# Grouped-query projection as three rounded products, head sums one tile ahead, gate products spread over the last tiles

### Which function is being tuned?

```python
D_MODEL, SEQ, DEC_SEQ, DEPTH, PAST_LEN = 1024, 128, 1024, 2, 128
GQA_HEADS, GQA_KV_HEADS, GQA_HD = 4, 2, 64

def rmsnorm(x, g):
    xf = x.astype(jnp.float32)
    y = xf * lax.rsqrt(jnp.mean(xf * xf, axis=-1, keepdims=True) + EPS)
    return (y * g.astype(jnp.float32)).astype(x.dtype)

def mixer(h, lp, layer_idx, ctx):
    z = h @ lp['w_in']                      # (n, 1024) @ (1024, P_IN)
    (m_cq, m_ckv, m_kr, m_gate, g_q, g_k, g_v, g_gate,
     d_q, d_k, d_v, d_gate, hy_in, hy_gate) = jnp.split(z, ...)
    ...
    gq = rmsnorm(g_q.reshape(b, n, GQA_HEADS, GQA_HD), lp['gqa_q_norm'])
    gk = rmsnorm(g_k.reshape(b, n, GQA_KV_HEADS, GQA_HD), lp['gqa_k_norm'])
    gv = g_v.reshape(b, n, GQA_KV_HEADS, GQA_HD)
    ...
    if ctx is not None:                     # sample tokens: rotary, and the cache ahead of them
        gq, gk = axial_rope(gq, row, col), axial_rope(gk, row, col)
    ...
    o_gqa = gqa_blocks(gq, k_g, v_g)        # softmax(q k^T / 8) v
    ...
    o = concat([..., o_gqa * jax.nn.silu(g_gate), ...])
    return o @ lp['w_out'], state
```

### Which lines change?

The GQA projection of tiles 2 to 8 is done in `gqa_project`: three fp32r products (rounded tokens by rounded weights, rounded tokens by rest of the weights, rest of the tokens by rounded weights). ScalarE rounds the weights at the tail of the latent attention and each token tile in the stage; VectorE makes the rests. Tiles are projected one further ahead: TensorE takes `parts_turned(i - 1)` and then tile i + 2. VectorE makes the head sums of tile i + 1 before it normalises tile i. The gate products stand in another order, with (0, 1), (1, 0) and (1, 1) ahead of the last three `parts_turned` within the loop.

```diff
--- before.py
+++ after.py
@@ -127,6 +127,11 @@
 ROPE_GQA = OT + 4 * TOK
 GAINS = ROPE_GQA + NT * 128
 ROPE_DIFF = (DQ + 128, SPLIT + 2 * 896)
+GQA_SPLIT = 2
+GQA_GATES = ((0, 0), (0, 1), (1, 0), (1, 1), (0, 2), (1, 2))
+GQA_W_HIGH = KB
+GQA_H_HIGH = (KB + 4096, TH["gqa"] + 1024)
+GQA_H_LOW = ((SPLIT + 2 * 896, SPLIT + 2 * 896 + 512), (TH["gqa"] + 2048, OT + 4 * TOK + 1792))
 CKEY_DIFF = SPLIT + 2 * 896 + NT * 128
 CKEY = {"gqa": GAINS + 384, "diff0": CKEY_DIFF, "diff1": CKEY_DIFF}
 ROT = CKEY_DIFF + 128
@@ -377,6 +382,11 @@
         w_low = pieces_of("w_low", [(W0 + part * 2048, WC) for part in range(4)], 4)
         o_high = pieces_of("o_high", [(HT + KD * WC + slot * D, P) for slot in range(3)], KD)
         o_low = pieces_of("o_low", [(SGH + TT * GW + slot * D, P) for slot in range(3)], KD)
+
+        gqa_w_high = pieces_of("gqa_w_high", [(GQA_W_HIGH + part * 2048, WC) for part in range(2)], 4)
+        gqa_w_low = pieces_of("gqa_w_low", [(W0 + part * 2048, WC) for part in range(2)], 4)
+        gqa_h_high = pieces_of("gqa_h_high", [(off, P) for off in GQA_H_HIGH], KD)
+        gqa_h_low = [pieces_of(f"gqa_h_low{slot}_", [(off, P) for off in offs], 4) for slot, offs in enumerate(GQA_H_LOW)]
 
         def at(off, *shape, parts=P, base=0):
 
@@ -829,6 +839,20 @@
                                   k == 0, k == KD - 1)
                     last.then_inc(*K.done(job))
 
+                def gqa_project(t, banks):
+
+                    for part in range(2):
+                        pe.wait_ge(*S.at("gqa_w_low", part))
+                    pe.wait_ge(*S.at("gqa_h_low", t))
+                    ps = claim(("proj", "gqa", t), banks)
+                    for k in range(KD):
+                        wh, wl = (w[k // 4][:, k % 4, :] for w in (gqa_w_high, gqa_w_low))
+                        hh, hl = gqa_h_high[t % 2][:, k, :], gqa_h_low[t % 2][k // 4][:, k % 4, :]
+                        mm(ps[:, :], hh, wh, k == 0, False)
+                        mm(ps[:, :], hh, wl, False, False)
+                        last = mm(ps[:, :], hl, wh, False, k == KD - 1)
+                    last.then_inc(*K.done(("proj", "gqa", t)))
+
                 def gate(grp, c, c0, f, i, banks):
 
                     weights(c)
@@ -1251,21 +1275,26 @@
                     vg = "gqa_gate" if grp == "gqa" else "diff_vg"
                     vg0, f = (0, 0) if grp == "gqa" else (GW, int(grp[4]))
                     gate(grp[:4], vg, vg0, f, 0, K.next())
+                    if grp == "gqa":
+                        gqa_project(GQA_SPLIT, K.next())
                     for i in range(1, TT + 1):
-                        if i == TT:
+                        if grp == "gqa" and i >= 7:
+                            gate("gqa", "gqa_gate", 0, *GQA_GATES[i - 6], K.next())
+                        elif i == TT:
                             gate(grp[:4], vg, vg0, f, 1, K.next())
                         parts_turned(grp, i - 1)
-                        t = i + AHEAD[grp] - 1
+                        t = i + GQA_SPLIT if grp == "gqa" else i + AHEAD[grp] - 1
                         if t < TT and grp == "gqa":
-                            project(grp, "proj", t, grp, 0, 512, K.next())
+                            gqa_project(t, K.next())
                         elif t < TT:
                             diff_project(grp, t, K.next())
                         elif t == TT and grp == "diff0":
                             prompt_values()
-                    gate(grp[:4], vg, vg0, f, 2, K.next())
                     if grp == "gqa":
-                        for i in range(3):
-                            gate("gqa", "gqa_gate", 0, 1, i, K.next())
+                        for f, i in GQA_GATES[4:]:
+                            gate("gqa", "gqa_gate", 0, f, i, K.next())
+                    else:
+                        gate(grp[:4], vg, vg0, f, 2, K.next())
                     parts_turned(grp, TT)
                     if grp != "diff1":
                         pe.wait_ge(*S.at(f"{grp[:4]}_values"))
@@ -1521,6 +1550,21 @@
                             exps(g)
                         if late(grp, g):
                             take(g - 2, 0)
+                        if grp == "mla" and len(units) + 1 <= g < len(units) + 3:
+                            gqa_round_weights(g - len(units) - 1)
+
+                def gqa_round_weights(part):
+
+                    act.wait_ge(*S.at(f"weights{SLOT['gqa', 0]}_loaded", ("gqa", 0)))
+                    act.wait_ge(*S.at("scores", ("mla", len(UNITS["mla"]) - 1)))
+                    nc.scalar.copy(gqa_w_high[part][:, :, :], W[:, SLOT["gqa", 0], 4 * part:4 * part + 4, :]
+                                   ).then_inc(*S.up("gqa_w_high", part))
+
+                def gqa_round_tokens(t):
+
+                    if t >= GQA_SPLIT + 2:
+                        act.wait_ge(*K.full(("proj", "gqa", t - 2)))
+                    nc.scalar.copy(gqa_h_high[t % 2][:, :, :], hT[:, :, t * P:(t + 1) * P]).then_inc(*S.up("gqa_h_high", t))
 
                 def out_square(t, half):
 
@@ -1706,7 +1750,9 @@
                             nc.scalar.copy(k_parts[0:96, :, kt * P:(kt + 1) * P],
                                            B(job, parts=96).rearrange("p (a n) -> p a n", a=4)).then_inc(*K.drained(job))
 
-                    order = six if grp == "gqa" else [(int(grp[4]), i) for i in range(3)]
+                    order = GQA_GATES if grp == "gqa" else [(int(grp[4]), i) for i in range(3)]
+                    if grp == "gqa":
+                        gqa_round_tokens(GQA_SPLIT)
                     for i in range(TT + 1):
                         if i < TT:
                             job, z = ("proj", grp, i), ZB + (i % 2) * WC
@@ -1719,13 +1765,17 @@
                             if grp == "gqa":
                                 ins = nc.scalar.copy(at(VV + key_tile(i) * GW, P), B(job)[:, 384:512])
                             ins.then_inc(*K.drained(job))
+                        if grp == "gqa" and i + GQA_SPLIT + 1 < TT:
+                            gqa_round_tokens(i + GQA_SPLIT + 1)
                         if i == 0:
                             gate_tanh(grp[:4], *order[0], order)
+                        if grp == "gqa" and i >= 7:
+                            gate_tanh("gqa", *order[i - 6], order)
                         if i >= 1:
                             parts_turned(i - 1)
                     if grp == "diff0":
                         keep_prompt_values()
-                    for f, i in order[1:]:
+                    for f, i in order[4 if grp == "gqa" else 1:]:
                         gate_tanh(grp[:4], f, i, order)
                     parts_turned(TT)
                     if grp == "diff0":
@@ -2297,12 +2347,36 @@
                         nc.vector.scalar_tensor_tensor(ql, q, scale, qh.bitcast(F32), ALU.mult, ALU.subtract)
                     tt(kd[:, :, 2, :], k, kd[:, :, 0, :].bitcast(F32), ALU.subtract).then_inc(*S.up("split", (grp, t)))
 
+                def head_sums(i):
+
+                    v.wait_ge(*K.emptied(("proj", "gqa", i)))
+                    z, r6 = ZB + (i % 2) * WC, st[:, 8 * (i % 2):8 * (i % 2) + 6]
+                    link(tt(at(SQ, 384), at(z, 384), at(z, 384), ALU.mult))
+                    link(nc.vector.tensor_reduce(r6, at(SQ, 6, 64), AX.X, ALU.add))
+                    nc.vector.tensor_scalar(r6, r6, 1.0 / 64, EPS, ALU.mult, ALU.add).then_inc(*S.up("variance", ("heads", i)))
+
+                def gqa_weights_rest(part):
+
+                    v.wait_ge(*S.at("gqa_w_high", part))
+                    v.wait_ge(*K.full(("proj", "gqa", GQA_SPLIT - 1)))
+                    tt(gqa_w_low[part][:, :, :], W[:, SLOT["gqa", 0], 4 * part:4 * part + 4, :],
+                       gqa_w_high[part][:, :, :].bitcast(F32), ALU.subtract).then_inc(*S.up("gqa_w_low", part))
+
+                def gqa_tokens_rest(t):
+
+                    v.wait_ge(*S.at("gqa_h_high", t))
+                    for part in range(2):
+                        ks = slice(4 * part, 4 * part + 4)
+                        last = tt(gqa_h_low[t % 2][part][:, :, :], hT[:, ks, t * P:(t + 1) * P],
+                                  gqa_h_high[t % 2][:, ks, :].bitcast(F32), ALU.subtract)
+                    last.then_inc(*S.up("gqa_h_low", t))
+
                 for grp, nh, n in (("gqa", 6, 64), ("diff0", 8, 32), ("diff1", 8, 32)):
                     if grp != "diff1":
                         v.wait_ge(*S.at(f"{grp[:4]}_params"))
                     if grp != "gqa":
                         v.wait_ge(*S.at("diff_rope", int(grp[4])))
-                    order = six if grp == "gqa" else [(int(grp[4]), i) for i in range(3)]
+                    order = GQA_GATES if grp == "gqa" else [(int(grp[4]), i) for i in range(3)]
                     og = OT + (2 if grp == "gqa" else 4) * TOK
                     if grp == "diff0":
 
@@ -2311,6 +2385,11 @@
```

(19 more changed lines are left out.)

### What did one profiled run look like?

The page is one execution under the profiler, slowest core; times in us unless marked ns, Lnnn a source line. Parts: engine busy times, 40 slices in busy tenths (PEclk is TensorE's granted clock), DMA queues, the critical chain, the costliest instruction groups (busy, mean ns, idle before and its releaser), DMA issues. The chain is left out here.

```text
span 2412.5 us, 36410 instructions
## 1 busy us (share of the span) xinstructions
PE 2256.2 (94%) x14536; PEld 1595.1 (66%) x14536; DVE 1307.9 (54%) x2454; ACT 942.1 (39%) x1939; POOL 264.2 (11%) x410
## 2 busy tenths in 40 slices
PE   6999999899999998989999999999999999889898
PEld 4656765685477776764766577657855777768657
DVE  3642764564656466583546246555645654855842
ACT  2322113453155265373224221135521652744721
POOL 0410001000100011011315000010011000110213
PEclk9999999899999999999999999999999999999999
DMA  7600100100020000113276001001001100002022
GB/s 237 244 36 29 57 18 1 54 1 15 3 76 1 4 4 7 37 36 126 85 238 236 31 1 57 18 9 46 1 15 37 42 1 7 1 7 72 2 87 88
DMA packets 75039, 124.93 MB, mean 52 GB/s; under 512 B 25778, under 2 KB 38962, under 8 KB 73332
## 3 DMA queue, kind: packets, MB, share of 16 engines
q1 hardware_dynamic: 73816, 121.64, 14.6%
q10 hardware_dynamic: 1056, 0.96, 0.2%
HBM read 105.38 MB, written 17.20 MB: 51 GB/s over the span
## 5 line engine op out<-in xcount | busy, mean ns | idle before, releaser
L666 PE MATMUL psum<-arena 128*32 128x128 f32 (+9 forms) x9392 | 1486.3, 389 | 57.3 <-issue 12.9
L666 PEld LDWEIGHTS psum<-arena 128*32 128x32 f32 (+3 forms) x9392 | 924.7, 150 | 544.5 <-issue 410.5
L670 PE MATMUL psum<-ident,arena 128*128 128x128 f32 (+1 forms) x2248 | 334.9, 279 | 71.6 <-ACT arena L1586 34.4
L1767 DVE TENSOR_TENSOR arena<-arena 128x256 f32<-128x256 f32 (+10 forms) x710 | 320.6, 496 | 146.7 <-ACT arena L1462 42.6
L670 PEld LDWEIGHTS psum<-ident,arena 128*128 128x128 f32 (+1 forms) x2248 | 253.7, 140 | 157.9 <-issue 105.4
L666 PE MATMUL psum<-k_parts,q_parts 96*128 96x384 f32 (+2 forms) x1000 | 269.6, 365 | 16.0 <-ACT arena L1497 4.7
L2061 DVE TENSOR_REDUCE st<-psum 128x1 f32<-128x1152 f32 (+1 forms) x144 | 177.8, 1236 | 55.2 <-PE psum L666 54.9
L2156 DVE TENSOR_REDUCE st<-psum 128x1 f32<-128x1152 f32 (+1 forms) x144 | 174.0, 1235 | 51.3 <-PE psum L666 51.0
L666 PEld LDWEIGHTS psum<-k_parts,q_parts 96*128 96x128 f32 (+1 forms) x1000 | 169.9, 192 | 34.1 <-issue 16.8
L1767 DVE TENSOR_TENSOR arena<-psum,arena 128x512 f32<-128x512 f32 (+2 forms) x104 | 57.2, 564 | 235.4 <-PE psum L666 235.4
L1497 ACT ACTIVATE arena<-psum,st 128x1152 f32<-128x1152 f32 (+1 forms) x144 | 162.4, 1128 | 53.8 <-DVE st L2061 46.3
(11 more groups left out here) (148 smaller groups left out, 1693.8 us busy)
## 6 DMA issues: line engine op xcount, KB each, us to landing
arena<-in_ada_w SPq DMA_DIRECT2D x12, 2048.0 KB, 9.1
arena<-in_w_in SPq DMA_DIRECT2D x10, 2048.0 KB, 8.8
arena<-in_x SPq DMA_DIRECT2D x18, 512.0 KB, 5.6
out_xs<-arena SPq DMA_DIRECT2D x18, 512.0 KB, 2.6
arena<-out_xs SPq DMA_DIRECT2D x18, 512.0 KB, 5.7
arena<-in_w_out SPq DMA_DIRECT2D x4, 2048.0 KB, 7.8
spectrum_kept<-arena SPq DMA_DIRECT2D x2, 2304.0 KB, 8.4
arena<-spectrum_kept SPq DMA_DIRECT2D x2, 2304.0 KB, 8.7
```

The lines of the kernel that those rows point to most:

```text
L666: return nc.tensor.matmul(out, lhsT, rhs, start=start, stop=stop)
L670: return nc.tensor.transpose(out, src, ident[0:n, 0:n])
L1767: return nc.vector.tensor_tensor(out, a, b, op)
```

### How long did it take before?

| | before |
|---|---|
| median of 3 runs | 2408.9 us |
| profiled execution | 2414.31 us, span 2412.5 us |
| mean granted TensorE clock | 0.986 |
| TensorE (PE) busy | 2256.2 us, 94% |
| VectorE (DVE) busy | 1307.9 us, 54% |
| ScalarE (ACT) busy | 942.1 us, 39% |
| GpSimd (POOL) busy | 264.2 us, 11% |

### What did the forecast say?

TensorE was taken as the bound where the change acts, but a ring of waits would outweigh its 20 us saving: about +18.5 us a layer, +37 us in two layers, giving 2446 us, with 8 chances in 10 for 2428 to 2460.

### What happened to the run time?

Slower: a run takes 2.8% more time than it did.

The changed kernel takes 2475.24 us (median of 4 runs, 2472.28 to 2477.96) against 2409.18 us before, measured beside it: ratio 1.0275, 95% interval 1.0263 to 1.0287. It is slower by 66 us, where 37 us were forecast.

The account below looks back on a forecast made before the run.

Parts of the forecast that it names:

- a ring of waits: GQA loop: from one projection's end to the next's start, waits through all engines take 5.6 us; a tile takes 11.1 us.
- 24 rounded products take 5.5 us: GQA projection on TensorE: products every 0.23 us, 1.4 us less for each of 7 tiles in 2 layers.
- The five longer intervals between projections: GQA loop, tiles 3 to 8: five intervals of 11.1 us against some 7.8, +16 us a layer.
- The start of the stage: First rounded projection waits some 2 us for the rest of the weights, the next one more: +9 us.
- 1.4 us for each of the last products: End of the GQA projections: a saving of 1.4 us each, set against the +16 and +9 us.
- the forecast 18.5 us a layer: GQA stage: +16 us and +9 us, less the last products' saving, leave about +18.5 us a layer.
- The gate products: GQA stage: spreading them comes after the last projection, so it fills none of the gaps; no size given.
- The way to the other side: GQA loop: ScalarE and VectorE run ahead, TensorE stays busy, 20 us saved, 2389 us; faster by over 0.2%: 0.08.

### Why was the prediction wrong?

**Main cause: a ring of waits, rightly foreseen.** The change makes TensorE wait for VectorE ahead of each rounded projection: 4.66 us with no product running, where the kernel before kept it busy in the loop. The prediction said that the new order closes a ring through all engines: TensorE's next projection waits for the rest of its tokens, that stands on VectorE behind the head sums of the tile before, these wait for ScalarE's copy, and this copy stands behind a rounding and the copies of transposes that start only when the last projection ends. The trace shows each link in this order and 5.7 us from the end of one projection to the start of the next, where 5.6 us were reckoned. Two kernels show that it is the cause. With the rest of the tokens made ahead of the head sums, and not one instruction more or less, the kernel took 2413.6 us instead of 2475.2. With the head sums made in the turn of their own tile, and not one tile ahead, it took 2407.8 us. The kernel before takes 2408.9 us.

**The step that failed: 24 rounded products take 5.5 us.** That is their time at the full clock, 0.23 us each, taken from an output product in which TensorE never waits. Behind each wait of 4.2 to 4.7 us TensorE was granted half of its clock, the level of 1.2 GHz, and 8 to 13 products came 0.43 us apart. A projection took 7.1 to 8.3 us, and a tile 12.8 to 14.0 us instead of 11.1. With the wait filled by 4.3 us of products whose result is thrown away the clock stayed full, a tile took 11.1 us and the kernel 2447.0 us, near the predicted 2446 us. So of the 66 us the waits, net of the cheaper products, make 38 and the half clock 28, and the range of 2428 to 2460 us left the second out. The changed kernel's own trace gives the same size: its twelve projections behind waits took 28.5 us more than at the full clock. The term could have been written down: a forecast that opens waits in a busy TensorE must price what comes behind them at both levels.

The Trainium skill has both parts of this, in "TensorE: Matmul & The Clock Gate". Its section "HAM oscillation — how this bites in real kernels" tells of a loop that waits ahead of each group of products, falls to the half clock in each wait and starts every group there; this trace agrees, with a granted clock of 0.50 to 0.53 behind each of the waits. In layer 0 the clock was still at 1.00 through the first of these waits and fell as its products began. Its section "Wait — 56ns, not 53.3ns?" gives 426.7 ns between products of 512 columns at the half clock and 215.7 ns at the full one. The trace agrees with the first, at 0.43 us; for these rounded products at the full clock it shows 0.227 us, and the measurement decides.

**The small terms cancelled.** The five longer intervals between projections were put at +16 us a layer, and with the waits filled they gave 15.6 us. The start of the stage was put at +9 us: some 2 us of wait for the rest of the weights, which took 1.49 us, and more ahead of the next projection, where TensorE waited 4.66 us. Less a wait of 0.98 us that stood there before, that is 5.2 us. Against it stood 1.4 us for each of the last products; to reach the forecast 18.5 us a layer these must come to 6.5 us, but only the projections of tiles 2 and 8 lie outside the five intervals, 1.3 us cheaper each at the full clock, 2.6 us. Both terms were about 4 us too large and cancelled, so it is luck that the kernel with filled waits came within 1 us of 2446.

**The gate products** were said to fill none of the gaps, and they fill none: all waits for the rest of the tokens lie ahead of a projection, the last projection ends at 685.59 us in layer 0, and the three large gate products follow it, with transposes between them and no gap.

**The way to the other side**, 20 us of saved products coming out whole, did not hold even with the ring cut: the better of the two orders tried took 2407.8 us. VectorE has 6.49 us of work for each tile, 1.3 us of it the new rest of the tokens; with its waits it paced that order at 7.34 us a tile, against 7.9 on average before. A projection fell from 6.9 to 5.55 us, and 0.7 to 0.8 us of the 1.3 us came back as a wait for VectorE.

### What carries over to other kernels?

Before an engine's steps are put ahead by one tile, write down for each engine, in its own order, what every step waits for, and follow the arrows until they come back: here two independent statements in the wrong order on VectorE cost 62 us. Work that feeds the busiest engine goes ahead of work that waits for that engine's last result. When a change makes a busy TensorE wait in every turn of a loop, price the products behind the wait at the half clock as well, and look at the granted clock before asking which engine slows them.

### What did the runs show of the hardware?

- Filling a wait with products that are thrown away made a kernel faster: 2447.0 us against 2475.2, with twelve fillers of 4.3 us. That shows what the half clock cost; it is no remedy, as putting the order right gave twice as much.
- Waits of 0.3 to 0.9 us in each tile, ahead of transposes or products, left the granted clock at 1.00 in the loop. Behind each wait of 4.2 to 4.7 us, with 1 us of transposes ahead of it, the products began at half.
- The pace of rounded products did not suffer from VectorE: 0.23 us apart while it normalised a tile beside them, in the kernel with the filled waits.
